# A decoder layer in split float32: the low part of a weight unit one turn after its high part

**Profile.** The page is one execution under the profiler, slowest core; times in us unless marked ns, Lnnn a source line. Parts: engine busy times, 40 slices in busy tenths (PEclk is TensorE's granted clock), DMA queues, the critical chain, the costliest instruction groups (busy, mean ns, idle before and its releaser), DMA issues.

```text
span 311.6 us, 4710 instructions; the slowest of 8 cores (308.5 to 311.6 us)
## 1 busy us (share of the span) xinstructions
PE 293.8 (94%) x1845; PEld 265.8 (85%) x1845; DVE 214.4 (69%) x367; ACT 174.3 (56%) x299; POOL 4.4 (1%) x18
## 2 busy tenths in 40 slices
PE   6589999989989999999999999999999998999992
PEld 4479888989989999999999999888888886888881
DVE  1377888995959687886969399984544458466615
ACT  3546455457486677768585857784355443334320
POOL 1000000000000000000000000000000000000001
PEclk9869999999999999999999999999999999999999
DMA  5953783455443334444443333646455563353003
GB/s 161 348 193 128 227 311 136 137 163 181 165 169 137 135 138 135 146 145 168 165 177 149 137 135 137 218 187 227 179 189 215 157 247 137 137 193 143 0 2 135
DMA packets 8661, 51.31 MB, mean 165 GB/s; under 512 B 1344, under 2 KB 1600, under 8 KB 3008
## 3 DMA queue, kind: packets, MB, share of 16 engines
q1 hardware_dynamic: 8640, 51.02, 46.1%
HBM read 49.96 MB, written 1.05 MB: 164 GB/s over the span
## 4 chain that ended last, share of the span: by engine, by line
PE 81%; DVE 9%; DMA 3%; ACT 2%; issue 2%; SPq 1%; DVEq 0%; POOLq 0%; POOL 0%; ACTq 0%
PE ring_ps L308 33%; PE ring_ps L318 30%; PE side_ps L318 7%; DVE w_lo L730 3%; DMA x_rows<-x 3%; PE side_ps L426 2%; PE side_ps L412 2%; PE side_ps L401 2%; DVE att L727 1%; PE ring_ps L369 1%; PE ring_ps L363 1%; DVE qu L730 1%; PE side_ps L350 1%; ACT w_hi L528 1%; DVE h_lo L730 1%
## 5 line engine op out<-in xcount | busy, mean ns | idle before, releaser
L730 DVE TENSOR_TENSOR w_lo<-w_raw,w_hi 128x1024 fp32r<-128x1024 f32 x90 | 109.6, 1222 | 63.8 <-ACT w_hi L528 63.6
L528 ACT ACTIVATE w_hi<-w_raw 128x1024 fp32r<-128x1024 f32 x90 | 93.8, 1055 | 53.1 <-PE ring_ps L318 43.6
L308 PE MATMUL ring_ps<-h_hi,w_lo 128*128 128x256 f32 (+1 forms) x320 | 91.1, 285 | 0.0
L308 PE MATMUL ring_ps<-h_hi,w_hi 128*128 128x256 f32 (+1 forms) x320 | 90.3, 282 | 0.0
L308 PE MATMUL ring_ps<-h_lo,w_hi 128*128 128x256 f32 (+1 forms) x320 | 90.3, 282 | 0.0
L308 PEld LDWEIGHTS ring_ps<-h_lo,w_hi 128*128 128x128 f32 x320 | 60.9, 190 | 0.3
L308 PEld LDWEIGHTS ring_ps<-h_hi,w_lo 128*128 128x128 f32 x320 | 60.8, 190 | 0.3
L308 PEld LDWEIGHTS ring_ps<-h_hi,w_hi 128*128 128x128 f32 x320 | 60.8, 190 | 0.0
L318 PE MATMUL ring_ps<-w_hi,h_lo 128*128 128x512 f32 x96 | 37.5, 391 | 0.0
L318 PE MATMUL ring_ps<-w_hi,h_hi 128*128 128x512 f32 x96 | 37.4, 389 | 0.0
L318 PE MATMUL ring_ps<-w_lo,h_hi 128*128 128x512 f32 x96 | 37.4, 389 | 0.0
(11 more groups left out here) (111 smaller groups left out, 371.4 us busy)
## 6 DMA issues: line engine op xcount, KB each, us to landing
w_raw<-weights SPq DMA_DIRECT2D x44, 1024.0 KB, 4.8
w_raw<-weights SPq DMA_DIRECT2D x2, 512.0 KB, 9.2
x_rows<-x SPq DMA_DIRECT2D x2, 512.0 KB, 10.7
out<-zc SPq DMA_DIRECT2D x4, 256.0 KB, 2.2
zc<-x SPq DMA_DIRECT2D x1, 512.0 KB, 3.4
prob<-g_post SPq DMA_DIRECT2D x1, 512.0 KB, 6.1
mask<-masks SPq DMA_DIRECT2D x1, 384.0 KB, 9.5
rope<-tables SPq DMA_DIRECT2D x1, 192.0 KB, 9.8
```

Of the source, the lines that this page charges most:

```text
L308: ins = nc.tensor.matmul(dst, w[:, kt, :], moving[:, kt, cols], start=kt == 0 and n == 0, stop=kt == KT - 1 and n == 2)
L528: return nc.scalar.activation(dst, src, ACT.Copy)
L730: return nc.vector.tensor_tensor(dst, a, b, ALU.subtract)
```

**Old kernel.**

- time, median of 3: 313.05 us (312.63 to 313.08)
- profiled execution, its time: 313.43 us
- its span on the slowest core (core 2): 311.6 us (cores 308.5 to 311.6)
- TensorE matmul busy: 293.8 us, 94%
- VectorE busy: 214.4 us, 69%
- ScalarE busy: 174.3 us, 56%
- VectorE idle before `w_lo`, until ScalarE's `w_hi`: 63.6 us, 49 times
- TensorE busy in 29.5 to 50 us: 20.50 of 20.50 us
- TensorE busy in 50 to 92 us: 39.53 of 42.00 us
- TensorE busy in 92 to 258.8 us: 166.8 of 166.8 us
- TensorE busy in 258.8 to 268 us: 7.65 of 9.20 us

**Computes.**

```python
h = rmsnorm(x, g_pre)
xc, bg, cg, zc, q, k, v, za, ga, gb = split(h @ w_in)
ua = silu(zc) * (bg * causal_conv3(cg * xc))
ya = ua @ w_proj_conv
ub = silu(za) * sliding_window_attention(rope(q), rope(k), v, sinks)   # 16 heads, window 128
yb = ub @ w_proj_attn
merged = sigmoid(ga) * ya + sigmoid(gb) * yb
out = x + rmsnorm(merged @ w_out, g_post)
```

**Modification.** VectorE's call in turn `now` makes the low part of unit `now + 3` instead of `now + 4`, so its third low part in the k and v stage moves into the first turn. ScalarE's high parts stay where they are. The left half's merged rows are transposed after units `YAB + 9` and `YAB + 10` instead of `YAB + 8` and `YAB + 9`, and their high and low parts are made one turn later as well.

```diff
@@ TensorE
                 slab_unit(unit, s, USE_YAB + TT * group, *left, token_cols)
-                if unit in (YAB + 2 * SLABS, YAB + 2 * SLABS + 1):
-                    transpose_merged(0, unit - YAB - 2 * SLABS)
+                if unit in (YAB + 2 * SLABS + 1, YAB + 2 * SLABS + 2):
+                    transpose_merged(0, unit - YAB - 2 * SLABS - 1)
@@ ScalarE
-                if now in (YAB + 2 * SLABS + 1, YAB + 2 * SLABS + 2):
-                    merged_hi(0, now - YAB - 2 * SLABS - 1)
+                if now in (YAB + 2 * SLABS + 2, YAB + 2 * SLABS + 3):
+                    merged_hi(0, now - YAB - 2 * SLABS - 2)
@@ VectorE
             for t in range(TILES):
                 k_and_v(t)
-                weights_lo(TILES + t)
+                if t < TT:
+                    weights_lo(TILES + t)
             for now in range(Q, UNITS):
...
-                weights_lo(now + AHEAD)
+                weights_lo(now + AHEAD - 1)
...
-                if now in (YAB + 2 * SLABS + 1, YAB + 2 * SLABS + 2):
-                    merged_lo(0, now - YAB - 2 * SLABS - 1)
+                if now in (YAB + 2 * SLABS + 2, YAB + 2 * SLABS + 3):
+                    merged_lo(0, now - YAB - 2 * SLABS - 2)
```

**Estimate beforehand.** TensorE was taken to set the time, so only its waits could be given back: 313.05 - 1.55 (merge) - 1.26 (attention start) = 310.2 us, forecast as 310.4 us for a new small wait, range 309.6 to 311.6 us.

**After the run.** Change in run time: -0.96%.

| | before | after |
|---|---|---|
| time, median of 6 | 313.19 us (312.63 to 313.92) | 310.18 us (309.68 to 310.66) |
| ratio | 1 | 0.9904, 95% interval 0.9887 to 0.9920 |
| span of the profiled execution (core 2 in both) | 311.6 us | 308.8 us |

The kernel is 3.0 us faster; 310.4 us had been forecast. Ratios and times are of undisturbed executions only; the profiled execution of the first experiment had two cores at a lower granted clock (0.90 against 0.98 to 0.99), and another core of it is read.

A forecast was written before the change was run, and what follows sets the result against it.

The forecast's parts named there:

- TensorE sets the time, and only its waits can be given back: Whole kernel: TensorE has no idle time from 92 us to the merge; no instruction is added or removed.
- The merge, minus 1.55 us: First transposition of merged rows: TensorE's 1.55 us wait goes, with one more unit ahead and the merge earlier.
- The attention start, minus 1.26 us, at worst 0.5 us: Third block of scores: TensorE's 1.26 us wait for the probabilities' low part goes whole; at worst 0.5 us of it.
- The other waits stay: Program start and transpositions of q before 67 us: waits stay, as VectorE is busy there, not waiting.
- The strongest rival: Before 67 us: later low parts make TensorE or weight transfers late, two 1.5 us waits, 314 us; slower 0.03.
- The sum: Whole kernel: 313.05 - 1.55 - 1.26 = 310.2 us, stated as 310.4 us.
- a new small wait: No place named: allowance for which 310.4 us was said instead of the summed 310.2 us.

The follow-up runs named there:

- the first experiment: Against the kernel after, VectorE makes the low part of unit now + 4 again; only the transposition of merged rows stays one unit later: 311.3 us, 0.9929 of before.

**Why the prediction was right.**

**The main cause.** VectorE works through its instructions in order, and before the change it stood 49 times, 63.6 us in all, before the high part of a weight unit that ScalarE had not finished. At two places the work behind it was work that TensorE needed. Making each low part one turn later took those stands off the way to two results: the low part of the attention probabilities before the third block of scores, and the first merge. With the low part later and the transposition of the merged rows put back to its old place, the kernel took 310.0 us, 0.9883 of before in the same series, against 310.18 us and 0.9904 for the full change; both TensorE waits, 1.26 us and 1.55 us, were gone. With the transposition later and the low part put back, it took 311.3 us, and the wait before the scores stayed.

**TensorE sets the time, and only its waits can be given back.** Right. VectorE's idle time before low parts fell by 35 us and the kernel gained 3.0 us. From 92 us to the merge TensorE had been busy throughout, and nothing changed there. The Trainium skill, "Perfetto Trace Analysis", section "Tensor Engine Instruction (MATMUL, LD_WEIGHTS)", says in a side remark that ScalarE, VectorE and GpSimd are strict FIFO engines; the trace agrees. At the merge VectorE stood 1.49 us before a low part, until 259.86 us, while the last product that the merge needs had ended at 258.67 us by the profile:

```profile
258.28 0.39 PE L318 MATMUL ring_ps<-w_hi,qu 128*128 128x512 f32 x1
258.76 1.06 ACT L528 ACTIVATE w_hi<-w_raw 128x1024 fp32r<-128x1024 f32 x1 [1.66 <-PE ring_ps L318]
```

ScalarE itself could only then begin the high part, since it takes the buffer of the unit that TensorE had just finished.

**The merge, minus 1.55 us.** Right in the outcome and in the place. TensorE's wait before the first transposition of the merged rows was to go, for two reasons given together: the transposition one unit later, and the merge freed of VectorE's wait. Each alone is enough: with only the transposition later the stretch from the first gate unit to the first output unit took 88.02 us, as with only the low part later and as with both, against 89.78 us before. The later transposition is thus no source of gain once the low part is later; it widens the margin between the merged rows and their transposition from about 0.7 to about 3.4 us.

**The attention start, minus 1.26 us, at worst 0.5 us.** Right: TensorE's wait before the third block of scores went whole, on every core. The prediction let the low parts that waited for ScalarE delay the low part of the probabilities in two ways, and both are seen. One goes through the exponentials and the high part of the probabilities: with the low parts of weight units 20 to 22 put back a turn earlier, VectorE was late with the maxima, ScalarE waited 2.72 us for them, and 0.2 to 0.3 us of TensorE's wait came back on all cores (310.66 us). The other is direct: in the kernel before, the high part of the probabilities was done at 88.82 us and VectorE took it up at 89.37 us, after the low part of unit 23. With unit 23 alone put back this costs nothing (310.03 us, no wait), as VectorE is early enough to be done with it. How the 1.26 us divide among these stands is read from traces, about 0.3, 0.45 and 0.55 us, and not shown run by run.

**The other waits stay.** Right: those of the start and the two before transpositions of q (1.2 us together, the longest 0.9 us) are there after as before. The strongest rival was that low parts or weight transfers come late before 67 us, at 314 us. Nothing of it came: TensorE waited for no low part and no transfer from the first q unit to 67 us, and the two profiled executions took 37.97 us each from the first q unit to the convolution run at 67 us. The 314 us do not follow from the two waits of 1.5 us that were named for it: on top of 310.2 us these give 313.2 us.

**The sum.** Two terms were sized slightly low. The two waits were taken at their idle times, 1.26 and 1.55 us; the chain shows that they cost 1.48 and 1.76 us, 3.24 us together and not 2.81 us: this is the step that missed, by 0.43 us. And 0.2 us had been added for a new small wait, which did not come. Against that, the profiled execution after was 0.45 us behind at the first q unit, before anything of the change acts, so its span shows 2.8 us. 310.4 us forecast and 310.18 us measured agree a little better than the terms do, and that is luck.

**What to carry to other kernels.**

On an engine that works in order, an instruction that waits for another engine's fresh result also holds everything behind it. Where the consumer has spare units of lead, call for that result one turn later, when it lies ready, and check the lead that is left against the slowest stretch. Count the gain by the waits of the engine that sets the time, here 2.8 of 35 us, and try the parts of a change apart: one of the two here was not needed.

**What had not been expected of the hardware.**

Each of the two waits of TensorE cost more than the idle time that the profile prints for it. In the chain, after the wait the eight score products took 1.18 us, and 0.96 us in an unbroken stream; the four transpositions 0.66 us against 0.44 us. At both places that is 0.22 us on top. The reason can be read from the timeline of before at the merge:

```profile
260.77 0.39 PE L318 MATMUL ring_ps<-w_lo,ua_hi 128*128 128x512 f32 x1
...
261.00 0.39 PE L318 MATMUL ring_ps<-w_hi,ua_hi 128*128 128x512 f32 x1
```

Products start 0.23 us apart and are each shown 0.39 us long, so the next could have started at about 261.23 us; the idle time is counted from the end at 261.39 us. From 261.23 us to the transposition at 262.94 us it is 1.71 us. The four transpositions are themselves shown 0.66 us long after the wait and 0.60 us in the kernel after, 0.06 us more. Together that is 1.77 us, against 1.76 us that the chain lost. So most of the 0.22 us is the way the idle time is counted: a wait of TensorE is better read from start to start. The Trainium skill, "Perfetto Trace Analysis", same section, says that the end shown for a TensorE instruction is estimated from its size and not observed; the rows fit this, since each product overlaps the next by 0.16 us.
